# A decoder trunk with expert rows: four weight slots, kept value compression weights, respread mixer work, and the order of the two gathers

## What was changed

The ring has four slots. `w1k` holds 24 blocks of weights in place of 16: the keys' 16 and the top 8 of the values', loaded once per layer for both blocks; only the bottom half of `nsa_w1_v` still goes through the ring. Gate projections take two matmuls in three ticks in place of three in four; with that the end of the mixer moves by 8 ticks (output projection at ticks 185 to 192 in place of 177 to 184). The query projections of heads 1 to 7 go at nine matmuls in four ticks from tick 205 to 254, in place of four matmuls in a tick at 197 to 208 and 242 to 257. The key scores of an expert unit move from tick 16 to tick 24 of its table, its softmax from 5 to 14. In the last twelve sums of the kernel VectorE takes rows 501, 504, 507 and 510, which TensorE summed before. GpSimd issues V row m ahead of U row m+5.

```diff
--- before.py
+++ after.py
@@ -93,21 +93,23 @@
     return n + 1 - act_jobs(n)
 
 
-WSLOTS = 5
+WSLOTS = 4
 SLOT_W = 2 * 1040
-L_SMALL, L_CMP, L_OUT, L_Q = 0, 16, 34, 38
-L_GATE = (12, 19, 24, 29)
-L_BR = (18, 23, 28, 33)
-LOADS = 46
+L_SMALL, L_CMP, L_OUT, L_Q = 0, 16, 33, 37
+L_GATE = (12, 18, 23, 28)
+L_BR = (17, 22, 27, 32)
+LOADS = 45
 
 
 TICKS = 256
-KEYS_AT = 16
+KEYS_AT = 24
 HP_FROM = TOPK * PH * (STEPS - 1) + 4
 
 
 def by_vector(n):
-    return n // (TOPK * PH) < STEPS - 1 and n % TOPK in DVE_ROWS
+    if n // (TOPK * PH) < STEPS - 1:
+        return n % TOPK in DVE_ROWS
+    return n >= TOPK * UNITS - 12 and n % 3 == 0
 
 
 SUMS_DVE = [sum(by_vector(m) for m in range(n + 1)) for n in range(TOPK * UNITS)]
@@ -138,7 +140,7 @@
     gate, br = [], []
     t = e + 1
     for i in range(4):
-        gate.append(spread(16, t, 3, 4))
+        gate.append(spread(16, t, 2, 3))
         if i == 0:
             out["cmp"] = max(e + 18, gate[0][-1] + 1)
         ready = (out["cmp"] + 8, out["cmp"] + 28, e + 12 + HP * (SLC0 - 1) + 14, e + 12 + HP * (HEADS - 1) + 12)[i]
@@ -150,7 +152,8 @@
     out["mT"] = t + 1
     out["out"] = spread(16, t + 5, 2, 1)
     out["x"] = out["out"][-1] + 1
-    q = spread(64, out["x"] + 8, 4, 1) + spread(64, 242, 4, 1)
+    q = spread(16, out["x"] + 8, 4, 1)
+    q += spread(112, q[-1] + 1, 9, 4)
     out["q"] = [q[16 * h:16 * h + 16] for h in range(PH)]
     return out
 
@@ -163,9 +166,10 @@
 C1 = C0 + 7
 T_NORM2 = TK["x"] + 2
 FIRST = TK["q"][0][15] + 1 - TICKS
+SECOND = TK["q"][1][15] + 1 - TICKS
 EARLY = 10
 assert TK["out"][-1] < T_NORM2 and T_NORM2 + 5 < TK["q"][0][0] and TK["q"][0][15] < TICKS - 64 + KEYS_AT
-assert TK["q"][3][15] < 242 and TK["q"][7][15] < TICKS + TK["gain1"] - EARLY
+assert TK["q"][7][15] < TICKS + TK["hT0"] - 1 - EARLY
 assert H0 + HP * (HEADS - 1) + 10 <= TK["mT"]
 
 
@@ -209,7 +213,7 @@
         hn = sb("hn", [P, 2, D])
         hT = sb("hT", [P, KC, P])
         rows = sb("rows", [P, ROWS, D])
-        w1k = sb("w1k", [P, 16, CMP_HID])
+        w1k = sb("w1k", [P, 24, CMP_HID])
         diag = sb("diag", [P, NDIAG, P])
         wring = sb("wring", [P, WSLOTS, SLOT_W])
 
@@ -425,8 +429,6 @@
                 eng.wait_ge(ex_full, s + 1)
             elif n in L_BR:
                 eng.wait_ge(pmm_full, JOBS * s + J_GATE + 4 * L_BR.index(n) + 4)
-            elif n == L_CMP:
-                eng.wait_ge(cmp_used, 2 * s + 2)
             elif n < L_GATE[1]:
                 eng.wait_ge(aux_full, AUX[s]["cmp_raw"] + 1)
             else:
@@ -505,16 +507,16 @@
                     chunk(s, L_SMALL + 4, w_in, D)
                     if s % NB == 0:
                         if l:
-                            sp.wait_ge(cmp_used, 2 * NB * l - 1)
-                        sp.dma_start(w1k[:, :, :], nsa_w1_k[l].rearrange("(k p) c -> p k c", p=P)).then_inc(k_landed, 16)
+                            sp.wait_ge(cmp_used, NB * l)
+                        sp.dma_start(w1k[:, 0:16, :], nsa_w1_k[l].rearrange("(k p) c -> p k c", p=P)).then_inc(k_landed, 16)
+                        sp.dma_start(w1k[:, 16:24, :],
+                                     nsa_w1_v[l].rearrange("(k p) c -> p k c", p=P)[:, 0:8, :]).then_inc(k_landed, 16)
                     chunk(s, L_SMALL + 8, w_in, 2 * D, SLOT_W // 2)
                     for i in range(4):
                         chunk(s, L_GATE[i], w_in, SMALL + BRANCH_GATE[i] * D)
                         if i == 0:
-                            for q in range(2):
-                                n = L_CMP + q
-                                load(s, n, slot(LOADS * s + n)[:, 0:2048].rearrange("p (k c) -> p k c", k=8),
-                                     nsa_w1_v[l].rearrange("(k p) c -> p k c", p=P)[:, 8 * q:8 * q + 8, :])
+                            load(s, L_CMP, slot(LOADS * s + L_CMP)[:, 0:2048].rearrange("p (k c) -> p k c", k=8),
+                                 nsa_w1_v[l].rearrange("(k p) c -> p k c", p=P)[:, 8:16, :])
                         v, ks = ((w_br_lru, 2), (w_br_fox, 2), (w_br_dil, 1), (w_br_nsa, 2))[i]
                         load(s, L_BR[i], pair_of(s, L_BR[i])[:, 0:ks, :], v[l].rearrange("(k p) c -> p k c", p=P))
                     if s == 0:
@@ -674,18 +676,19 @@
                             for k in range(16):
                                 if k % 4 == 0:
                                     yield C0 + 4 * t + k // 4
-                                if t == 0:
-                                    if k == 0:
-                                        pe.wait_ge(k_landed, 16 * (l + 1))
-                                    w = w1k[:, 8 * (k // 8):8 * (k // 8) + 8, :]
+                                c = 2 * t + k // 8
+                                if c < 3:
+                                    if c == 0 and k == 0:
+                                        pe.wait_ge(k_landed, 32 * (l + 1))
+                                    w = w1k[:, 8 * c:8 * c + 8, :]
                                 else:
                                     if k % 8 == 0:
-                                        landed(pe, s, L_CMP + k // 8)
-                                    w = slot(LOADS * s + L_CMP + k // 8)[:, 0:2048].rearrange("p (k c) -> p k c", k=8)
+                                        landed(pe, s, L_CMP)
+                                    w = slot(LOADS * s + L_CMP)[:, 0:2048].rearrange("p (k c) -> p k c", k=8)
                                 r = 32 * (k % CG)
                                 last = mmul(paux[r:r + n, t * CMP_HID:(t + 1) * CMP_HID], cin[:, t, k, 0:n], w[:, k % 8, :],
                                             start=(k < CG), stop=(k >= 16 - CG), skip_group_check=True)
-                                if (t, k) in ((0, 15), (1, 7)):
+                                if (t, k) == (1, 7):
                                     last.then_inc(cmp_used, 1)
                         last.then_inc(aux_full, 1)
                         yield C1 + 2
@@ -853,7 +856,9 @@
                         weigh(n)
                     if tick == FIRST:
                         key_scores(0)
-                    if -1 <= g < UNITS - 2 and j == KEYS_AT:
+                    if tick == SECOND:
+                        key_scores(1)
+                    if 0 <= g < UNITS - 2 and j == KEYS_AT:
                         key_scores(g + 2)
                     for lane in lanes:
                         lane.to(tick)
@@ -1128,7 +1133,7 @@
                     n = (tick + 1 - SUM_AT) // 2
                     if tick % 2 == 1 and 0 <= n < TOPK * UNITS and not by_vector(n):
                         diagonal(n)
-                    if -1 <= g < UNITS - 1 and j == 5:
+                    if -1 <= g < UNITS - 1 and j == 14:
                         softmax_exp(g + 1)
                     for lane in lanes:
                         lane.to(tick)
@@ -1164,6 +1169,9 @@
 
                 for m in range(-LEAD, TOPK * UNITS):
                     n = m + LEAD
+                    if m >= 0:
+                        pool.wait_ge(dots_done, m + 1)
+                        gather(peer_v, m)
                     if n < TOPK * UNITS:
                         if n % TOPK == 0:
                             g = n // TOPK
@@ -1176,9 +1184,6 @@
                         if n >= ROWS:
                             sums_wait(pool, n - ROWS)
                         gather(peer_u, n)
-                    if m >= 0:
-                        pool.wait_ge(dots_done, m + 1)
-                        gather(peer_v, m)
 
             @block.vector
             def _(dve):
```

## What the kernel has to compute

```python
for l in range(DEPTH):
    h = rms_norm(x, norm1_g[l])
    proj = h @ w_in[l]
    ...
    # inside the fourth branch, for keys and for values:
    return jax.nn.gelu(flat @ w1) @ w2            # w1: 2048 x 256, compression
    ...
    merged = (gates[:, :, 0] * (o_fox @ w_br_fox[l])
              + gates[:, :, 1] * (o_lru @ w_br_lru[l])
              + gates[:, :, 2] * (o_dil @ w_br_dil[l])
              + gates[:, :, 3] * (o_nsa @ w_br_nsa[l]))
    x = x + merged @ w_out[l]
    h2 = rms_norm(x, norm2_g[l])
    x = x + peer_ffn(h2, peer_w_q[l], peer_sub_keys[l], peer_u[l], peer_v[l])
return rms_norm(x, final_g)

# peer_ffn, per block of 128 tokens
top_s, pos = lax.top_k(cand.reshape(PEER_BLOCK, PEER_HEADS, k * k), k)
expert = jnp.take_along_axis(cand_idx.reshape(PEER_BLOCK, PEER_HEADS, k * k), pos, axis=-1)
act = jax.nn.gelu(jnp.einsum('td,thkd->thk', xb, u[expert]))
return jnp.einsum('thk,thkd->td', (g * act.astype(jnp.float32)).astype(x.dtype), v[expert])
```

## Baseline

| | before |
|---|---|
| median of three runs | 1949.18 us |
| the profiled execution's own time | 1947.65 us |
| its span | 1945.9 us |
| TensorE busy | 1599.4 us (82%) |
| VectorE busy | 1354.0 us (70%) |
| GpSimd busy | 1140.7 us (59%) |
| ScalarE busy | 381.1 us (20%) |
| moved by DMA | 740.25 MB, mean 380 GB/s |
| of it gathers (queue 0) | 537.42 MB, 69.8% of 16 engines' span |
| of it other loads (queue 1) | 201.56 MB, 27.0% |

### One profiled run, no edit

The page is one execution under the profiler, slowest core; times in us unless marked ns, Lnnn a source line. Parts: engine busy times, 40 slices in busy tenths (PEclk is TensorE's granted clock), DMA queues, the critical chain, the costliest instruction groups (busy, mean ns, idle before and its releaser), DMA issues.

```text
span 1945.9 us, 19701 instructions
## 1 busy us (share of the span) xinstructions
PE 1599.4 (82%) x5142; PEld 785.3 (40%) x5142; DVE 1354.0 (70%) x3704; ACT 381.1 (20%) x1192; POOL 1140.7 (59%) x1085
## 2 busy tenths in 40 slices
PE   7998688899896768898887669899978777777776
PEld 3553634454353423444435343345434443222222
DVE  1431477878777776787866777787877687777753
ACT  2321121322120121132212112132212112111111
POOL 2000266565657777555666776656656777777773
PEclk9999889899998989999998889999998998999999
DMA  9667599999999999999999999999999999999996
GB/s 352 226 197 252 219 413 411 407 404 370 413 411 388 410 400 399 410 408 411 381 412 390 407 411 411 387 403 412 400 411 410 389 375 412 409 409 409 409 409 260
DMA packets 211848, 740.25 MB, mean 380 GB/s; under 512 B 21800, under 2 KB 34692, under 8 KB 211736
## 3 DMA queue, kind: packets, MB, share of 16 engines
q0 software_dynamic: 147984, 537.42, 69.8%
q1 hardware_dynamic: 63752, 201.56, 27.0%
HBM read 737.85 MB, written 1.05 MB: 380 GB/s over the span
## 4 chain that ended last, share of the span: by engine, by line
PE 37%; DMA 27%; DVE 18%; issue 10%; POOL 6%; ACT 2%; POOLq 0%; DVEq 0%; SPq 0%; ACTq 0%
DMA rows<-in_peer_u_dram,gidx 24%; PE acc L844 13%; PE pmm L562 12%; POOL rows L1160 6%; DVE rows L1550 6%; PE pmm L822 5%; DVE x L1576 3%; PE pmm L598 1%; PE psc L622 1%; DMA rows<-in_peer_v_dram,gidx 1%; PE paux L550 1%; PE ppo L646 1%; PE ppo L637 1%; DMA wring<-in_peer_w_q_dram 1%; DMA wring<-in_w_in_dram 1%
## 5 line engine op out<-in xcount | busy, mean ns | idle before, releaser
L844 PE MATMUL acc<-rows,diag 128*128 128x512 f32 x1568 | 797.2, 643 | 235.1 <-ACT diag L1115 145.7
L1160 POOL DMA_INDIRECT rows<-in_peer_u_dram,gidx x512 | 555.9, 1086 | 380.6 <-DVE x L1576 184.6
L1160 POOL DMA_INDIRECT rows<-in_peer_v_dram,gidx x512 | 558.9, 1092 | 208.0 <-issue 145.5
L1550 DVE CUSTOM_DVE_ANT_0 rows<-rows,hn 128x1024 f32<-128x1024 f32 x388 | 474.6, 1224 | 179.4 <-DMA rows<-in_peer_u_dram,gidx 172.6
L844 PEld LDWEIGHTS acc<-rows,diag 128*128 128x128 f32 x1568 | 297.1, 203 | 640.8 <-issue 418.9
L562 PE MATMUL pmm<-wring,hT 128*128 128x512 f32 x1024 | 506.1, 615 | 13.2 <-DMA wring<-in_w_in_dram 9.8
L562 PEld LDWEIGHTS pmm<-wring,hT 128*128 128x128 f32 x1024 | 191.6, 199 | 208.0 <-issue 188.9
L1115 ACT ACTIVATE diag<-ident,wv 128x128 f32<-128x128 f32 x392 | 145.8, 392 | 343.6 <-DVE wv L1569 340.7
L1550 DVE CUSTOM_DVE_ANT_0 rows<-rows,pmm 128x1024 f32<-128x1024 f32 x124 | 151.4, 1221 | 84.0 <-DMA rows<-in_peer_u_dram,gidx 82.2
L1576 DVE SCALAR_TENSOR_TENSOR x<-rows,wv,x 128x1024 f32<-128x1024 f32 x120 | 154.3, 1286 | 0.1
L822 PEld LDWEIGHTS pmm<-hT,wring 128*128 128x128 f32 x1024 | 126.1, 199 | 31.3 <-issue 16.9
(11 more groups left out here) (249 smaller groups left out, 1215.9 us busy)
## 6 DMA issues: line engine op xcount, KB each, us to landing
wring<-in_w_in_dram SPq DMA_DIRECT2D x96, 1024.0 KB, 9.5
wring<-in_peer_w_q_dram SPq DMA_DIRECT2D x32, 1024.0 KB, 10.0
wring<-in_w_in_dram SPq DMA_DIRECT2D x16, 1040.0 KB, 9.3
wring<-in_w_out_dram SPq DMA_DIRECT2D x16, 1024.0 KB, 9.1
wring<-in_nsa_w_v_dram SPq DMA_DIRECT2D x8, 1024.0 KB, 30.8
rows<-in_peer_u_dram,gidx POOLq DMA_INDIRECT x512, 10.6
rows<-in_peer_v_dram,gidx POOLq DMA_INDIRECT x512, 10.7
w1k<-in_nsa_w_k_dram SPq DMA_DIRECT2D x2, 2048.0 KB, 22.2
```

Of the source, the lines that this page charges most:

```text
L844: last = mmul(acc[:, half, :], diag[:, m % NDIAG, :], rows[:, n % ROWS, 512 * half:512 * half + 512], start=first, stop=True, skip_group_c ...
L1160: nc.gpsimd.indirect_dma_start(out=rows[:, n % ROWS, :], out_offset=None, in_=table.rearrange("l e d -> (l e) d"), in_offset=bass.Indirect ...
L1550: V.tensor_tensor_reduce(out=rows[:, r, :], in0=rows[:, r, :], in1=h, scale=1.0, scalar=0.0, op0=ALU.mult, op1=ALU.add, accum_out=actv[:, ...
```

## On the chip

The kernel now needs 3.1% more time.

The changed kernel takes 2012.29 us (median of 4 runs, 2001.13 to 2016.59) against 1949.81 us before (1947.83 to 1951.24): a ratio of 1.0312, 95% interval 1.0269 to 1.0356. It is 62.5 us slower, well outside the range of the prediction. The changed kernel's own runs spread by 15 us; the profiled one, with 2001.13 us (span 1999.3 us), is the fastest of them.

A forecast was written before the change was run, and what follows sets the result against it. The prediction took DMA bytes as the bound: -5 (kept half) - 5 (evenness) - 2.5 (end) + 3 (start), about -9.5 us, gave 1939.5 us, with 1924 to 1956 us in 8 cases of 10.

The forecast's parts named there:

- The bound named: From the first gather near 210 us: DMA engines full, bytes the limit, most slices moving 400 to 413 GB/s.
- one slot less ahead: At the start: the shorter ring, together with the third megabyte, about 2 us more; thinner filling of attention another 1 us.
- the third megabyte: At the start: compression weights loaded ahead of a projection already waiting 4.93 us for weights; part of about 2 us more.
- Kept half: Value compression weights: top half stays for each layer's second block, two loads or 2.1 MB fewer, about 5 us less.
- Evenness: Mixer's projections and attention: slower gate projections and spread query projections win back part of lost DMA rate, about 5 us.
- V ahead of U: Gathers: V no longer queues behind the wait for sums, U asked for up to one dot later; counted as zero.
- The end: Last twelve sums, 10.55 us of TensorE: VectorE takes four, 24 matmuls become 16, about 2.5 us less.
- The start: Before the first gather: third megabyte ahead of a projection, one slot less, thinner attention filling; 3 us more in all.
- The way to slower that was named: VectorE's 200 waits for U each 0.09 us longer: 18 us on top, 1957 us; slower overall given 0.23.

## Afterwards

### Why the prediction was wrong

The main cause of the slowdown is that TensorE, which works in order, stands for weights that could not be asked for in time, and the sums, the row slots and the next rows of U stand behind it. The kernel took 62.5 us more (2012.29 against 1949.81 us). TensorE's waits for weights of the projections and the queries were 22.3 us before and 119.2 us after. With four slots alone they were 51.5 us (23.8 us more time), with the query projections spread alone 66.2 us (24.5 us), with four slots and the kept half loaded early 68.4 us (37.9 us): each time a part of the wait was hidden and the rest was lost. Behind the stalls TensorE's granted clock was lower too (0.914 on average in place of 0.938); its busy time is 1600.0 us in place of 1599.4 us for 16 matmuls fewer of 5142, and no run separates what the clock costs by itself. Made alone, the ring of four with the kept half where the change loads it costs 37.9 us, the query spread 24.5 us, the new gather order 5.6 us: 68.1 us together. The parts that were not tried alone (gate spread, key scores and softmax moved, the last twelve sums) would then have given back about 5.6 us, if parts add up; that difference is of the size of the runs' own spread.

**The bound named was DMA bytes, and the price of the shorter ring was looked for only in the start.** The changed kernel moved 2.1 MB less in 53.4 us more (the two profiled executions), at 369 in place of 380 GB/s: bytes did not set its time. The step that failed is the reading of the ring: about 3 us was set for "one slot less ahead" and the third megabyte, in the start alone; the query spread, counted as a gain, failed for the same reason. What was missed is that two groups of slots are not freed one by one. The third small projection frees its four slots together, when the last 16 columns have been read; the first 4 MB of query weights free theirs together after head 3. A ring of four then has nothing ahead. With four slots alone the kernel took 1970.51 us, 23.8 us more than its 1946.72 us before, and TensorE waited 7.24 us for the first gate projection's weights of step 1, where with five slots it went straight on. A load of the ring lands 9 to 11 us after its issue (medians), so a first load asked for when it is needed costs about that; of four asked for together behind head 3 the last landed after 22.04 us. The Trainium skill, DMA: Bandwidth & Descriptors, section Anatomy of one DMA — SWDGE (gpsimd) path, says that the engines that move the data wait on no semaphore: the wait is done by the issuing sequencer before dispatch. The trace agrees: in the changed kernel SyncE issues the loads for head 4 from 632.42 us on, as head 3's last matmuls, begun at 632.00 us, end. By that section's fit (2.0 us and 436 GB/s, for loads issued from GpSimd) 1,024 KB would be an estimate of 4.4 us; here, beside the gathers, the medians are 9.3 and 10.9 us, and the measurement decides.

**Kept half, forecast -5 us: no gain seen, and 14 us lost by its place.** With the ring of four in both, the kernel without the kept half took 1970.51 us and the one with it loaded late 1970.81 us: 2.1 MB less moved, and no gain seen. The four runs of the first spread by 14 us, so a gain of 5 us is not excluded by them. Loaded where the change puts it, 1985.93 us against 1948.0 us: at the change of layer the issue of this one load took 16.95 us, the projection loads behind it in SyncE's order began 17.0 us after that of the keys' load had ended in place of 6.5 us, and TensorE waited 22.52 us for them in place of 7.63 us.

**Evenness, forecast -5 us: the query part costs 24.5 us.** Spreading a demand helps only where its supply is spread as well. The old pattern had a pause from tick 208 to 242 between head 3 and head 4, and in that pause 4 MB of weights landed: in the second step the last three loads were issued by 595.6 us and landed within 17.8 us, and head 4 began at 648.31 us without a wait. All of TensorE's waits for query weights came to 12.5 us before, to 73.1 us after. The new one runs head 4 right behind head 3. The spread alone took 1972.53 us against 1948.0 us; the old pattern put back into the changed kernel took 1987.86 us in place of 2012.29 us, 24.4 us less. The gate spread may have helped: in the first expert step, from number 3 to number 6 of its eight units of 16 rows, the changed kernel gains 8.2 us on the kernel before (20.4 to 12.2 us behind), the changed kernel with the old query pattern 6.6 us, and none of the five runs with the old gate ticks gains more than 0.5 us there. But the key scores and the softmax moved in the same two kernels, and none of the three was tried alone, so this stays open.

**V ahead of U, forecast 0: 5.6 us.** 1953.59 us against 1948.0 us, ratio 1.0021 (1.0008 to 1.0034). The 184.6 us that GpSimd waited for VectorE's sums were not time to be won: with V ahead they came to 23.4 us, and its waits for VectorE's dots grew from 65.1 to 265.1 us. TensorE's weight loads no longer waited for V (205.2 to 10.7 us), but VectorE waited longer for U (254.9 to 274.8 us).

**The end, forecast -2.5 us: the right way, and less of it.** From the start of the last dot to the addition of the last sum it took 13.07 us before and 11.41 us after, 1.7 us less; the last chain of sums went from x24 in 10.55 us to x16 in 8.82 us. With only the order of the gathers changed it took 13.07 us, so this gain does not come from that order; the moved sums fit it. They were not tried alone, so whether the kernel's time gets all of it is open. The prediction read x24 as twelve sums; a float32 matmul counts as two in such a row (392 sums of two matmuls stand as x1568), so it was six sums that became four.

**The start, forecast +3 us: +10.1 us.** The row numbers of the first gather were taken at 219.57 us in place of 209.50 us. Ring and kept half without the rest gave +11.7 us, the ring alone +4.8 us, the kept half late +6.7 us.

**The way to slower that was named** (U lands later, 0.09 us more on each of VectorE's 200 waits, 18 us) had the right symptom: those waits grew by 46.7 us to 301.6 us. But the new order of the gathers alone brought 19.9 us of this waiting and 5.6 us of time, and the query spread alone 27.8 us of waiting (282.7 us). Nor were these waits a measure of the limit, as the prediction took them: with four slots alone they fell to 250.4 us, and the kernel took 23.8 us more.

### What to carry to other kernels

The length of a ring is to be counted against the largest group of slots that is freed together, not in bytes: a ring as long as the group has nothing of the next group ahead, and one more slot holds only one load of it. Before smoothing a burst of consumers, look whether the gap behind it is the landing time of the next weights. And where one engine issues all weight loads in order, a load put in early for later use can delay those behind it, as the kept half did by its place (14 us); place it behind those that are needed first.

### What the runs showed of the hardware

A 1 MB load issued right behind the keys' 2 MB load held SyncE for 16.95 us at the change of layer (17.33 us in the changed kernel), and for 4.24 us in the start of the changed kernel, where no gathers run; issued late it took 0.47 us. Both loads land in rows of 256 floats, 1 KB. No run here shows why the issue is held.

The landing time of gathers is not fixed: 10.6 us (U) and 10.7 us (V) in the kernel before, 8.9 and 8.7 us in the changed one, which asks for them in a different order and moves 369 in place of 380 GB/s. With only the order changed they were 9.5 and 9.2 us at 379 GB/s. In both, the rows landed faster and the kernel was slower.
